# One modulation group moved from the mixer to the routing, another from the routing to the end of the experts' stage

## What was changed

The four items of group 4 leave the mixer (only one modulation item is left behind each of `w_in4` to `w_in7`) and are computed in the four places of the routing in which group 5 was. The four items of group 5 are loaded behind the last expert and ahead of `a_qkv`, and are computed right behind the last expert; the norm's matmuls then wait for its `add_rows`. Two of the six items of `a_qkv` are still loaded into the slots that the experts leave; the other four follow as slots come free. Waits, banks and the small transfers (bias, rows) are moved along.

```diff
@@ -55,8 +55,8 @@
 def stream_plan():
-    after = [2, 2, 2, 2, 2, 2, 2, 2, 0, 0]
-    assert 4 + sum(after) == 20
+    after = [2, 2, 2, 2, 1, 1, 1, 1, 0, 0]
+    assert 4 + sum(after) == 16
     plan = {"ada0": 0}
     plan.update({f"ada_item{n}": n for n in range(4)})
     n, g = 4, 4
...
@@ -68,7 +68,7 @@
             n += 1
             g += 1
     for name, k in (("conv_out", 1), ("high_conv", 1), ("m_out", 1), ("high_m", 1), ("w_out0", 1), ("high_w0", 1),
-                    ("w_out1", 1), ("high_w1", 1), ("ada5", 4), ("moe", 3 * NBLK), ("a_qkv", 6), ("ada6", 4), ("ada7", 4),
+                    ("w_out1", 1), ("high_w1", 1), ("ada4", 4), ("moe", 3 * NBLK), ("ada5", 4), ("a_qkv", 6), ("ada6", 4), ("ada7", 4),
                     ("a_o", 2), ("ffn0", 2 * FJ), ("b_qkv", 3), ("ada8", 4), ("b_o", 2), ("ffn1", 2 * FJ)):
         plan[name] = g
         if name.startswith("ada"):
...
@@ -310,7 +310,7 @@
         def rows_at(g):
-            return part[:, g % 2, :] if g < 6 else late_rows
+            return part[:, g % 2, :] if g < 5 else late_rows
         tmp = part
         wc = part[:, :, :].rearrange("p b (t n) -> p b t n", t=TT)
...
@@ -551,7 +551,7 @@
             for j in range(2):
                 g = plan[f"w_out{j}"]
                 load(slot(g, KC, 512), kxn(a["w_out"][0])[:, :, j * 512:(j + 1) * 512], g)
-            for n in range(20, 24):
+            for n in range(16, 20):
                 ada(n)
...
@@ -584,9 +584,13 @@
             def first_late(spilled_rows):
                 n0 = plan["moe"] + 3 * (MAIN + spilled_rows)
-                for j in range(NS):
+                for j in range(4):
                     g = LATE + j
                     sp.wait_ge(ring_used, n0 + j - NS + 1)
+                    sp.dma_start(slot(g, 2, 2048), ada_source(20 + j)).then_inc(full_late[g % NS], 16)
+                for j in range(2):
+                    g = LATE + 4 + j
+                    sp.wait_ge(ring_used, n0 + 4 + j - NS + 1)
                     sp.dma_start(slot(g, KC, 512), kxn(a["a_w_qkv_2"][0])[:, :, j * 512:(j + 1) * 512])\
                       .then_inc(full_late[g % NS], 16)
...
@@ -605,6 +609,9 @@
                 down_(MAIN - 1, MAIN - 1, last=True)
                 first_late(0)
+            for j in range(2, 6):
+                g = plan["a_qkv"] + j
+                load(slot(g, KC, 512), kxn(a["a_w_qkv_2"][0])[:, :, j * 512:(j + 1) * 512], g)
             for n in range(24, 32):
                 ada(n)
             for j in range(2):
...
@@ -674,10 +681,10 @@
                 b = a["b_ada"][0, g % 3 * 2048:(g % 3 + 1) * 2048] if l == 0 else a["ada_b_2"][l - 1, g % 3 * 2048:(g % 3 + 1) * 2048]
                 if g >= 2:
                     wait_stored(pool, g - 2)
-                if g >= 7:
+                if g >= 6:
                     wait_stored(pool, g - 1)
                 if g >= 2:
-                    pool.wait_ge(tp_free, turned_rows[g - 1 if g >= 7 else g - 2])
+                    pool.wait_ge(tp_free, turned_rows[g - 1 if g >= 6 else g - 2])
                 pool.dma_start(rows_at(g)[0:97:32, :], b.rearrange("(q n) -> q n", q=4)).then_inc(bias_in[g % 2], 16)
             load_bias(0)
...
@@ -742,9 +749,9 @@
             for t in range(TT):
                 pool.wait_ge(sq_done, t + 1)
                 root(rstd[:, 0, t:t + 1], stat[:, 0, t:t + 1], stat2[:, 0, t:t + 1], D, RMS_EPS, rstd_done)
-            for g in range(5):
+            for g in range(4):
                 store_rows(g)
-                if g + 2 < 5:
+                if g + 2 < 4:
                     load_bias(g + 2)
                 if g == 1:
                     load_mod(0, 2)
...
@@ -777,9 +784,9 @@
             settle()
             pool.memset(xg[:, :, 2 * S:XS], 0.0).then_inc(iota_ready, 1)
+            load_gain(7)
+            store_rows(4)
             load_mod(1, 2)
-            load_gain(7)
-            store_rows(5)
             read(pool, "slot", 1)
...
@@ -809,6 +816,7 @@
                 for q in range(2):
                     pair_weights(q, i)
             pool.wait_ge(ovf_ready, 1)
+            load_bias(5)
             spilled = pool.value_load(ovf[0:1, SPILL:SPILL + 1], min_val=0, max_val=SPILL)
             with pool.If(spilled > 0):
                 with pool.Fori(MAIN // BODY, NBLK // BODY) as i:
...
@@ -817,13 +825,14 @@
             wait_x(pool, 2)
+            store_rows(5)
             load_mod(1, 5)
-            load_bias(6)
             pool.dma_start(ropec[:, :, 0:8], a["cos_a"].rearrange("(t p) n -> p t n", p=P)).then_inc(att_in, 16)
             pool.dma_start(ropes[:, :, 0:8], a["sin_a"].rearrange("(t p) n -> p t n", p=P)).then_inc(att_in, 16)
             for v, name in enumerate(("a_lam_q1_2", "a_lam_k1_2", "a_lam_q2_2", "a_lam_k2_2")):
                 pool.dma_start(lamv[:, v, :], a[name].broadcast_to([P, A_HD])).then_inc(att_in, 16)
+            load_bias(6)
             store_rows(6)
             load_bias(7)
...
@@ -1166,7 +1175,7 @@
             w_in(9, 1, g)
             owed[0] += 1
             numerator(3)
-            turn_rows(4)
+            turn_rows(3)
             def u_ready_(hf, t, k, y):
...
@@ -1202,7 +1211,7 @@
                                ready=merged_ready if n == 0 else None)
             for j in range(4):
                 read(pe, "wo", j)
-            partial(20, bank_of("slot", 1))
+            partial(16, bank_of("slot", 1))
             norm_feature(1, h)
             for c in range(KC):
                 wait_chunk(pe, 1, c, "act" if c // 2 % 2 == 0 else "dve")
...
@@ -1320,20 +1329,21 @@
             pe.wait_ge(picked, 1)
             for u in range(2):
                 gather(4 * u, 4, 0, P, u)
-            partial(23, bank_of("slot", 1))
+            partial(19, bank_of("slot", 1))
             gate_up(0)
             owed[0] += 1
             for k in range(KC):
                 pe.wait_ge(ga_done, k + 1)
                 gather(k, 1, P, 3 * P, k % 2)
             pe.wait_ge(diag_ready, 1)
-            pe.wait_ge(row_done, 6)
+            pe.wait_ge(row_done, 5)
             for z in range(2):
                 pe.matmul(output("slot", z)[:, :], ones[:, :], diag[:, 4 * z:4 * z + 4, :].rearrange("p a n -> p (a n)"),
                           start=True, stop=True).then_inc(g_full, 1)
             pe.wait_ge(g_free["dve"], used_before("aq"))
             pe.wait_ge(ga_done, 2 + KC)
-            turn_rows(5)
+            turn_rows(4)
+            turned()
             turn_hidden(0, used=0)
             for b in range(BODY):
                 block(b)
...
@@ -1351,6 +1361,9 @@
             with pe.Else():
                 last_block(MAIN - 1)
             late[0] = True
+            for n in range(20, 24):
+                partial(n, sc[0])
+            pe.wait_ge(row_done, 6)
             norm_feature(2, ysum)
...
@@ -1358,6 +1371,7 @@
             wait_x(pe, 2)
             project_split("a_qkv", [[(name, 2 * j + t) for t in range(TT)] for name in ("aq", "ak", "av") for j in range(2)],
                           hhi, hlo, norm_ready(2))
+            turn_rows(5)
             for n in range(24, 28):
                 partial(n, sc[0])
             for z in range(2):
...
@@ -2467,8 +2480,9 @@
                    .then_inc(p_low, 1)
             subtract("a_qkv", 0)
-            wait_stored(dve, 5)
+            wait_stored(dve, 4)
             add_sums(0)
+            add_rows(5)
             def split_heads(l, n_fill):
```

More of the change, by code:

```diff
@@ L382, in wait_chunk @@
             eng.wait_ge({"act": ht_act, "dve": ht_dve}[who], n)
-        turned_rows = {0: 2, 1: 4, 2: 5, 3: 6, 4: 8, 5: 15, 6: 24, 7: 37, 8: 51}
-        ROWS_AFTER = {3: 1, 5: 2, 7: 3}
+        turned_rows = {0: 2, 1: 4, 2: 5, 3: 7, 4: 14, 5: 15, 6: 24, 7: 37, 8: 51}
+        ROWS_AFTER = {3: 1, 5: 2}
         HALF_NORMS = {1: 0, 4: 1, 5: 2, 6: 3, 7: 4}
@@ L404, in parts_of @@
                          for v, z in ((ring_low, g + 1), (ring_low, g), (ring, g)))
-        LATE = plan["a_qkv"]
+        LATE = plan["ada5"]
         assert LATE % NS == (plan["moe"] + 3 * MAIN) % NS
@@ L768, in _ @@
             load_gain(2)
-            load_bias(5)
+            load_bias(4)
             for t in range(TT):
@@ L921, in partial @@
                     pe.wait_ge(csb_ready, 1)
-                if n % 4 == 0 and 8 <= n < 20:
+                if n % 4 == 0 and 8 <= n < 16:
                     pe.wait_ge(row_done, n // 4 - 1)
@@ L1131, in scores @@
                     pe.wait_ge(qk_silu, 2 * CC)
-                    pe.wait_ge(row_done, 5)
+                    pe.wait_ge(row_done, 4)
                 if hd >= 2:
@@ L1217, in _ @@
             last.then_inc(g_full, 1)
-            partial(21, bank_of("slot", 1))
+            partial(17, bank_of("slot", 1))
             o = output("rank", 0)
@@ L1226, in _ @@
             pe.matmul(o[:, 2 * NE:3 * NE], ones[:, :], mm_[:, 1, :], start=False, stop=True).then_inc(g_full, 1)
-            partial(22, bank_of("slot", 1))
+            partial(18, bank_of("slot", 1))
```

(21 more changed lines are left out.)

## What the kernel has to compute

```python
def first_block(x, c, w_ada, b_ada, ...):
    mod = jax.nn.silu(c) @ w_ada[l] + b_ada[l]            # 1024 x 6144
    sh1, sc1, gt1, sh2, sc2, gt2 = jnp.split(mod, 6, axis=-1)
    h = modulate(rmsnorm(x, g_norm1[l]), sh1, sc1)
    y = hybrid_mixer(h, w_in[l], ...)
    x = x + gt1[:, None, :] * y
    h = modulate(rmsnorm(x, g_norm2[l]), sh2, sc2)
    y = hierarchical_moe(h.reshape(B * S, D), ...).reshape(B, S, D)
    x = x + gt2[:, None, :] * y
    return rmsnorm(x, g_final)
...
def second_block(x, c, ada_w, ada_b, ...):
    for i in range(2):
        mod = (jax.nn.silu(c) @ ada_w[i] + ada_b[i])[:, None, :]   # 1024 x 6144
        shift1, scale1, gate1, shift2, scale2, gate2 = jnp.split(mod, 6, axis=-1)
        h = rmsnorm_2(x, norm1_g[i]) * (1.0 + scale1) + shift1
        y = diff_attention(h, ...) if i == 0 else axial_gqa(h, ...)
        x = x + gate1 * y
        h = rmsnorm_2(x, norm2_g[i]) * (1.0 + scale2) + shift2
        x = x + gate2 * swiglu(h, f_w_in[i], f_w_out[i])
    return rmsnorm_2(x, final_g)
```

## Where the time went without the edit

| what | value |
|---|---|
| time, median of 3 (lowest to highest) | 1483.42 us (1481.82 to 1484.59) |
| the profiled execution: time, span | 1483.2 us, 1481.2 us |
| TensorE (matmul) busy | 1339.8 us, 90% |
| VectorE, ScalarE, GpSimd busy | 623.0, 409.9, 169.2 us |
| DMA | 410.65 MB, mean 277 GB/s |
| the chain that ended last | PE 61%, DMA 25%, DVE 8% |
| mean granted clock | 0.971 |

### One profiled run, no edit

The page is one execution under the profiler, slowest core; times in us unless marked ns, Lnnn a source line. Parts: engine busy times, 40 slices in busy tenths (PEclk is TensorE's granted clock), DMA queues, the critical chain, the costliest instruction groups (busy, mean ns, idle before and its releaser), DMA issues.

```text
span 1481.2 us, 19625 instructions
## 1 busy us (share of the span) xinstructions
PE 1339.8 (90%) x8039; PEld 944.3 (64%) x8039; DVE 623.0 (42%) x1014; ACT 409.9 (28%) x598; POOL 169.2 (11%) x212
## 2 busy tenths in 40 slices
PE   5799999889998899889986997899999898999997
PEld 2474456656544444444442784689999766899996
DVE  1166446452111111111114545755555675565554
ACT  1102053222000000000001536543333435443333
POOL 2000001013132112211320000000000030000000
PEclk9899999979999999999999999999999999999999
DMA  9899932677999999999999647534455655245530
GB/s 385 301 354 373 354 127 89 249 319 309 428 423 428 425 427 425 427 425 428 424 427 397 222 185 284 195 134 171 170 192 202 237 197 187 85 160 201 179 113 29
DMA packets 110679, 410.65 MB, mean 277 GB/s; under 512 B 5768, under 2 KB 50953, under 8 KB 85022
## 3 DMA queue, kind: packets, MB, share of 16 engines
q1 hardware_dynamic: 106800, 403.72, 69.9%
q0 software_dynamic: 2288, 4.93, 1.2%
q10 hardware_dynamic: 1534, 1.21, 0.3%
HBM read 408.72 MB, written 1.12 MB: 277 GB/s over the span
## 4 chain that ended last, share of the span: by engine, by line
PE 61%; DMA 25%; DVE 8%; issue 3%; ACT 3%; POOL 1%; SPq 0%; ACTq 0%; DVEq 0%; POOLq 0%
DMA ring<-in_w_e_up 22%; PE bank L1462 16%; PE bank L979 9%; PE bank L1503 8%; PE bank L1249 6%; PE bank L1026 6%; PE bank L1017 3%; PE bank L931 3%; DMA phase<-in_w_in 2%; DMA ring<-in_w_ada 2%; PE bank L1261 1%; PE bank L1283 1%; PE bank L1235 1%; PE bank L957 1%; ACT hT L1626 1%
## 5 line engine op out<-in xcount | busy, mean ns | idle before, releaser
L1249 PE MATMUL bank<-ring,hT 128*64 128x256 f32 x2048 | 231.7, 382 | 24.7 <-DMA ring<-in_w_e_up 15.1
L1249 PEld LDWEIGHTS bank<-ring,hT 128*64 128x64 f32 x2048 | 145.0, 137 | 102.3 <-DMA ring<-in_w_e_up 24.6
L2609 DVE TENSOR_TENSOR ring_low<-ring,w_high_part 128x2048 fp32r<-128x2048 f32 x66 | 150.9, 2292 | 76.5 <-ACT w_high_part L1910 75.4
L1462 PE MATMUL bank<-h_high,w_high_part 128*128 128x256 f32 x640 | 181.2, 283 | 1.5 <-DVE ring_low L2609 1.5
L1462 PE MATMUL bank<-h_high,ring_low 128*128 128x256 f32 x640 | 181.1, 283 | 0.0
L1462 PE MATMUL bank<-h_low,w_high_part 128*128 128x256 f32 x640 | 181.1, 283 | 0.0
L1910 ACT CAST w_high_part<-ring 128x2048 fp32r<-128x2048 f32 x64 | 121.5, 1904 | 59.1 <-PE bank L1503 59.1
L1283 PE MATMUL bank<-ring,phase 128*64 128x512 f32 x512 | 116.7, 597 | 19.7 <-DMA ring<-in_w_e_down 16.5
L1462 PEld LDWEIGHTS bank<-h_high,w_high_part 128*128 128x128 f32 x640 | 122.8, 192 | 2.6 <-DVE ring_low L2609 1.9
L1787 ACT ACTIVATE phase<-bank 128x256 f32<-128x256 f32 x32 | 12.3, 384 | 402.3 <-PE bank L1249 402.3
L1462 PEld LDWEIGHTS bank<-h_low,w_high_part 128*128 128x128 f32 x640 | 122.8, 192 | 0.7
(11 more groups left out here) (414 smaller groups left out, 1918.9 us busy)
## 6 DMA issues: line engine op xcount, KB each, us to landing
ring<-in_w_e_gate SPq DMA_DIRECT2D x32, 2048.0 KB, 24.2
ring<-in_w_e_up SPq DMA_DIRECT2D x32, 2048.0 KB, 23.4
ring<-in_w_e_down SPq DMA_DIRECT2D x32, 2048.0 KB, 23.2
ring<-in_ada_w SPq DMA_DIRECT2D x24, 2048.0 KB, 9.8
ring<-in_f_w_in SPq DMA_DIRECT2D x44, 1024.0 KB, 7.6
ring<-in_w_ada SPq DMA_DIRECT2D x12, 2048.0 KB, 17.0
ring<-in_f_w_out SPq DMA_DIRECT2D x22, 1024.0 KB, 6.0
ring<-in_w_in SPq DMA_DIRECT2D x10, 2048.0 KB, 8.1
```

Of the source, the lines that this page charges most:

```text
L1249: last = pe.matmul(sc[0][64 * n:64 * n + 64, m * 256:(m + 1) * 256], xw[:, b % 2, k, :], s[:, k, n * 256:(n + 1) * 256], start=(k == 0), s ...
L1462: last = pe.matmul(sc[m][:, u * S:(u + 1) * S], w[z][:, k, u, :], (hhi, hlo)[y][:, k, :], start=(k == 0 and z == y), stop=(k == KC - 1 and ...
L2609: dve.tensor_tensor(unit(kind, g, ring_low), unit(kind, g), hi.bitcast(F32), ALU.subtract).then_inc(w_low, 1)
```

## Expected

The prediction took TensorE to bound the mixer and the weight stream the experts' stage, with VectorE then waiting for a_qkv's first item. It summed 1483.4 - 7.1 + 20 + 1 = 1497.3 us, range 1490 to 1502 us.

## On the chip

Run time went up by 0.73%.

| kernel | median of 5 (lowest to highest) | ratio to before (95% interval) | profiled span |
|---|---|---|---|
| before | 1484.26 us (1481.82 to 1484.82) | | 1481.2 us |
| after | 1493.93 us (1491.94 to 1498.31) | 1.0073 (1.0056 to 1.009) | 1492.2 us |

The change makes the kernel slower by 0.73%, which is 10.8 us of 1484.26 (8.3 to 13.4); the two profiled spans differ by 11.0 us. The kernel before was timed anew beside the experiments (medians 1483.39 and 1483.91 us), and each of them is compared with its own.

The account below looks back on a forecast made before the run.

Parts of the forecast that it names:

- The gain in the mixer: In the mixer, bound by TensorE, four modulation items leave the chain, at 3.57 us a pair, so it ends 7.1 us earlier.
- The price behind the last expert: Behind the last expert, a_qkv's first item lands 21.6 us later, after group 5's loads, so the experts' sums begin 20 us later.
- The rest: Behind the last expert, new matmuls (7.1 us) hide under the wait; bias addition (0.7) and turning of rows add about 1 us.
- Two readings behind the sum: Behind the last expert: DMA full until about 829 us; four later a_qkv items each hide under over 14 us of TensorE work.
- A step that did not hold as it was put: The experts' stage, bound by its stream, simply begins and ends 7.1 us earlier.
- The other side: Behind the last expert, a_qkv's first transfer is off the path: about 1477 us; chance 0.06 for faster by over 0.2%.

## Afterwards

### Why the prediction was right, and where its terms were off

**The cause of the loss.** The change puts 8 MB of modulation weights ahead of the attention's first weights (a_qkv) behind the last expert, and VectorE must, by its program's order, subtract the first half of that a_qkv item before it sums the experts' outputs. The item landed at 813.0 us instead of 799.5, VectorE stood 12.1 us for the cast, and the sums began 11.2 us late; the kernel became 10.8 us slower. This is the path that the prediction named. Two runs show it as the cause. With nearly all of those 8 MB not loaded, but all matmuls and waits kept, the changed kernel took 1477.8 us against 1483.4 for the kernel before. With all of them loaded, but the cast and the subtraction put behind the sums, it took 1483.1 us: the order alone undid the loss of about 11 us.

The Trainium skill, page "TensorE: Matmul & The Clock Gate", section "Architectural detail: the array is 16× 32×32, not 1× 128×128", says that ScalarE's and VectorE's queues are strictly in order. The trace agrees: VectorE stood 12.06 us, until 814.96 us, before the subtraction, though the last scatter, which the sums need, had ended at 806.7 us.

**The gain in the mixer: right, about 7 us.** The prediction took TensorE as the bound there and counted two pairs of modulation items at 3.57 us. In the changed kernel four w_in items are each followed by 1.85 us instead of 3.57 (6.9 us together), and the last expert's `up` product began at 777.07 instead of 784.14 us, 7.1 us early. That TensorE's time counts there, and not the stream of weights, was shown from both sides: the matmuls of these four items shortened by 6.0 us, with all bytes loaded, made the kernel before 5.5 us faster (ratio 0.9963), and nearly all of their bytes left out, with all matmuls kept, made no measurable difference (1.0007, 0.9994 to 1.002).

**The price behind the last expert: right in kind, 20 us forecast, 18.3 us found.** The 18.3 us are the 11.2 us by which the sums began late and the 7.1 us by which the last `up` product began early. Relative to the experts' stage, which ran 7.1 us earlier, the a_qkv item landed 20.6 us later (813.03 - 799.51 + 7.07); the prediction had 21.6, that is 5.4 us for each of four items. The rate it took was that of a_qkv's own transfers, 385 to 392 GB/s in the windows from 790 to 810 us before the change; the modulation items moved at 416 to 419 GB/s in the windows from 790 to 800 us after it. From the landing to the sums it took 4.3 us (1.90 for the cast, 2.29 for the subtraction), where the prediction rounded to 5. The sums thus began at 817.3 us; the prediction's 826 less its own 7.1 is 819. The bytes are not all of the delay of the item: with nearly all of them left out it landed at 796.7 us, 16.4 us earlier than in the changed kernel, and could not land sooner, as its load was issued only when the fifth slot of the ring came free (787.5 us).

**The rest: 1 us forecast, nothing found.** The new matmuls lay under the wait, as forecast (806.59 to 813.66 us, with the sums at 817.3). The bias addition of group 5 did enter the path (0.68 us at 825.26), but the shift was 11.2 us at the sums and 11.0 at the end of the span. The terms found give the profiled difference, -7.1 + 18.3 - 0.2 = +11.0 us, against a forecast of -7.1 + 20 + 1 = +13.9, stated as 1497 us. The measured 1493.9 us lies in the range of 1490 to 1502.

**Two readings behind the sum were wrong, without effect on it.** The prediction called the DMA full until about 829 us. Before the change it moved 241 GB/s from 820 to 825 us and 263 from 825 to 830, so the upper end of its 5.3 to 5.9 us for one item was no price at full rate. It also gave TensorE over 14 us of work for each later a_qkv item. From the projection's second half on, five and a half items took 60.3 us before the change and 60.4 after it, 11 us each, without a wait in between; that these items cost nothing was right.

**A step that did not hold as it was put.** The prediction said that the experts' stage would begin and end 7.1 us earlier. That held up to the last `up` product, but the last scatter began only 0.9 us early. The last `down` product lasted 10.1 us instead of 3.7: it was broken by a gap of 2.7 us in which TensorE waited for nothing that the profile shows, and its matmuls ran at a granted clock of 0.50 to 0.53 of full speed (the lower level, 1.2 GHz), where the kernel before had 1.00. TensorE had stood for 3 us ahead of it in both kernels. In the changed kernel this costs nothing, as it lies under the wait for a_qkv. It shows as soon as that wait is gone: with the sums put first, they began at 806.0 us, not at 798 to 800, and the time was 1483.1 us where 1480 was expected. So the sum came out near for the right main reason, while 6 of its 7.1 us of gain had been lost and hidden: that the loss did not show in the time was luck. The gap goes with the changed code. It stands in all three traces of it, each time after 5 of the product's 16 instructions (2.7, 2.1 and 2.7 us), and in none of the four traces of the code before or of its variants. In each of the three a transfer of 16 KB on an instruction queue lies within about half a us of the start of the gap (794.0 to 794.5 us in the changed kernel, whose gap begins at 794.2), though such a transfer also passes without a gap (800.5 to 801.0 us in the same trace). That code arriving late makes the gap was not tested, and stays open. The clock's part is another matter: a slow product without the gap (6.5 us) was seen in a kernel whose only difference from the kernel before was the size of four loads, so that part varies without the change.

**The other side.** The rival, a faster kernel of about 1477 us, needed the a_qkv item to lie off the path. The run with nearly all of the 8 MB left out looks like that (1477.8 us), so its price was near, and its condition did not hold. The near price is partly luck: in that run too the last `down` product was slow (8.1 us instead of 3.7), and TensorE ran the norm's 32 matmuls in 4.1 us at a granted clock of 1.00, where the kernel before took 6.2 us, mostly at 0.50.

### What to carry to other kernels

Before weights are put into a stream that several stages share, look at who stands at the head of an engine's program waiting for the item behind them. Preparing the next stage's weights ahead of this stage's last sums cost next to nothing while they came early. Once four items stood before them in the stream, it held up the sums by 11 us, and 16 us came back when those items' bytes were left out. If the weights are put far back, put the instruction that waits for them behind the work that does not need them. An experiment that removes work must be checked in its own trace to have removed time.

### What was not expected of the hardware

- Matmuls with 32 stationary columns whose outputs lie in different strips of 32 partitions ran side by side: 8 instructions took 3.62 us and 32 took 3.64 us. The Trainium skill, page "TensorE: Matmul & The Clock Gate", section "Part 3: Packing small matmuls — row/col tiling", tells that small matmuls in different tiles of the array run concurrently. The trace agrees for four strips in float32; only shortening the columns (512 to 64) shortened them, from 3.64 to 0.65 us.
- Items of the same 2 MB moved at 385 to 392 GB/s as a_qkv (790 to 810 us before the change) and at 416 to 419 GB/s as modulation weights (790 to 800 us after it). In the code the first has pieces of 512 numbers and the second of 2048; that the piece is the reason was not tried.
- The granted clock fell to 0.50 in the last expert's `down` product of the changed kernel and stayed at 1.00 in that of the kernel before, though TensorE had stood for 3.0 and 3.2 us ahead of it. Of the seven traces of this case, five show it at or near 0.50 in all or most of that product and two at 1.00.
